# Neighbourhood attention: one head per step, or two heads side by side on halves of the array

### What is the reference?

```python
NA_HEADS, NA_HD = 8, 64
def row_block(r):                       # latent queries: 256 local keys with bias, 256 context keys
    ...
    s_loc = jnp.einsum('bqhd,bikhd->bhqik', q_r, k_b).astype(f32) + bias[None]
    s_loc = jnp.where(col_mask[:, None, :], s_loc, -jnp.inf).reshape(B, NA_HEADS, GRID_W, n_loc)
    s_ctx = jnp.einsum('bqhd,bchd->bhqc', q_r, kc).astype(f32)
    p = jax.nn.softmax(jnp.concatenate([s_loc, s_ctx], axis=-1), axis=-1).astype(v.dtype)
    o = jnp.einsum('bhqk,bkhd->bqhd', p[..., :n_loc], v_b.reshape(B, n_loc, NA_HEADS, NA_HD))
    return o + jnp.einsum('bhqc,bchd->bqhd', p[..., n_loc:], vc)
if ctx_out:                             # context queries: 256 context keys
    s = jnp.einsum('bqhd,bkhd->bhqk', qc * scale, kc).astype(f32)
    p = jax.nn.softmax(s, axis=-1).astype(vc.dtype)
    yc = jnp.einsum('bhqk,bkhd->bqhd', p, vc).reshape(B, -1, NA_W)
```

### Which lines change?

A unit is now a pair of heads, one stream and one tile of queries: 16 units in layer 0 and 8 in layer 1. A unit has two half-steps, and the order of events holds `2 * len(na_units) + 3` of them. In the first half-step PE forms the outputs of both heads of unit t-2 on every second unit (head 0 on columns 0 to 63, head 1 on 64 to 127 of bank 7), then the scores of both heads of unit t (head 0 from rows 0 to 63 into bank 4, head 1 from rows 64 to 127 into bank 5), then turns head 0 of unit t-1. In the second half-step it turns head 1. VectorE does both biases and maxima in the first half-step and both scalings in the second; ScalarE does both exponentials in the first. One copy takes the outputs of both heads. The probabilities and their turned form get another layout, and the buffer of the rotary products moves to the expert's output buffer, which is unused then.

```diff
--- before.py
+++ after.py
@@ -148,9 +148,8 @@
         V = U[:, 7, :].rearrange("p (i n) -> p i n", i=4)
         gates = U[:, 8, :].rearrange("p (d i n) -> p d i n", d=2, i=4)
         glaT = U[:, 8, :].rearrange("p (k t) -> p k t", k=8)
-        Pb = U[:, 9, 0:1024].rearrange("p (b n) -> p b n", b=2)
-        PT = U[:, 9, 1024:3072].rearrange("p (b j q) -> p b j q", b=2, j=4)
-        rtmp = U[:, 9, 3072:4096].rearrange("p (f n) -> p f n", f=2)
+        Pb = U[:, 9, 0:2048].rearrange("p (b h n) -> p b h n", b=2, h=2)
+        PT = U[:, 9, 2048:4096].rearrange("p (h j q) -> p h j q", h=2, j=4)
         S = U[:, 9, :].rearrange("p (d s e) -> p d s e", d=2, s=8)
         mT = U[:, 9, :].rearrange("p (k t) -> p k t", k=8)
         nv = U[:, 10, 0:2048].rearrange("p (i n) -> p i n", i=4)
@@ -184,6 +183,7 @@
         xcur = sb("token_block", [P, 256])
         xblk = sb("token_blocks", [P, SLOTS * 256])
         yblk = sb("output_blocks", [P, SLOTS * 256])
+        rtmp = yblk[:, 0:1024].rearrange("p (f n) -> p f n", f=2)
         yg = U[:, 4:6, :].rearrange("p a (b n) -> p (a b) n", b=4)
         z = U[:, 6, :].rearrange("p (i n) -> p i n", i=4)
         fin = U[:, 7, :].rearrange("p (i n) -> p i n", i=4)
@@ -342,7 +342,7 @@
 
         def na_units(l):
 
-            return [(h, s, i) for h in range(NH) for s in range(q_tiles(l) // 2) for i in range(2)]
+            return [(p, s, i) for p in range(NH // 2) for s in range(q_tiles(l) // 2) for i in range(2)]
 
         NA0 = [0, len(na_units(0))]
         GT0 = [0, GH * q_tiles(0)]
@@ -357,7 +357,7 @@
 
             tiles = [(chunk_index(l, n, j), i) for n, j in (("q", 0), ("k", 0), ("v", 0), ("v", 1))
                      for i in range(gemm_tiles(l, n))]
-            steps = len(na_units(l)) + 3
+            steps = 2 * len(na_units(l)) + 3
             slots = (len(tiles) - 4) * KT
             ev, t, k0 = [], 0, 0
             for n, tile in enumerate(tiles):
@@ -536,35 +536,41 @@
                     pe.wait_ge(acc_free["act"], EVAC[last][1])
                     turn_modulations(ps[:, bank, :], job_number(("ada", job[1], 4 * job[2]))[1]).then_inc(acc_ready, 1)
 
-            def na_step(l, t):
-
-                u0, units = NA0[l], na_units(l)
-                if t < len(units):
-                    h, s, i = units[t]
-                    hp, k0 = (h % 2) * HD, s * SEQ
-                    if u0 + t >= 2:
-                        pe.wait_ge(na_e, u0 + t - 1)
-                    nc.tensor.matmul(ps[:, 4 + t % 2, k0:TOK], nqT[hp:hp + HD, h // 2, (2 * s + i) * P:(2 * s + i + 1) * P],
-                                     nkT[hp:hp + HD, h // 2, k0:TOK], start=True, stop=True).then_inc(na_sc, 1)
-                if 0 <= t - 2 < len(units):
-                    h, s, i = units[t - 2]
-                    pe.wait_ge(na_p, u0 + t - 1)
-                    if u0 + t - 2:
-                        pe.wait_ge(na_tc, u0 + t - 2)
+            def na_step(l, e):
+
+                u0, units, (t, hd) = NA0[l], na_units(l), divmod(e, 2)
+                if hd == 0:
+                    if 0 <= t - 2 < len(units) and t % 2:
+                        p, s, i = units[t - 2]
+                        us = (u0 + t - 2) // 2
+                        pe.wait_ge(na_tc, 2 * (u0 + t - 1))
+                        if us >= 2:
+                            pe.wait_ge(na_oc, us - 1)
+                        for j in range(2 * s, 4):
+                            for o in range(2):
+                                h = 2 * p + o
+                                mm = nc.tensor.matmul(ps[HD * o:HD * o + HD, 7, us % 2 * 256:us % 2 * 256 + 256],
+                                                      nv[:, j, h * HD:(h + 1) * HD], PT[:, o, j, :],
+                                                      start=(j == 2 * s), stop=(j == 3), skip_group_check=True)
+                        mm.then_inc(na_o, 1)
+                    if t < len(units):
+                        p, s, i = units[t]
+                        if u0 + t:
+                            pe.wait_ge(na_e, 2 * (u0 + t))
+                        for o in range(2):
+                            mm = nc.tensor.matmul(ps[:, 4 + o, s * SEQ:TOK],
+                                                  nqT[HD * o:HD * o + HD, p, (2 * s + i) * P:(2 * s + i + 1) * P],
+                                                  nkT[HD * o:HD * o + HD, p, s * SEQ:TOK], start=True, stop=True)
+                        mm.then_inc(na_sc, 1)
+                if 0 <= t - 1 < len(units):
+                    p, s, i = units[t - 1]
+                    done = 2 * (u0 + t - 1) + hd
+                    pe.wait_ge(na_p, done + 1)
+                    if done:
+                        pe.wait_ge(na_tc, done)
                     for j in range(2 * s, 4):
-                        mm = turn(ps[:, 6, j * P:(j + 1) * P], Pb[:, (t - 2) % 2, j * P:(j + 1) * P])
+                        mm = turn(ps[:, 6, j * P:(j + 1) * P], Pb[:, (t - 1) % 2, hd, j * P:(j + 1) * P])
                     mm.then_inc(na_tp, 1)
-                if t - 3 >= 0 and (t - 3) % 2:
-                    h, s, i = units[t - 3]
-                    hs, hp = (t - 3) // 2, (h % 2) * HD
-                    pe.wait_ge(na_tc, u0 + t - 2)
-                    if u0 // 2 + hs >= 2:
-                        pe.wait_ge(na_oc, u0 // 2 + hs - 1)
-                    for j in range(2 * s, 4):
-                        mm = nc.tensor.matmul(ps[hp:hp + HD, 7, (hs % 2) * 256:(hs % 2) * 256 + 256],
-                                              nv[:, j, h * HD:(h + 1) * HD], PT[:, hs % 2, j, :],
-                                              start=(j == 2 * s), stop=(j == 3), skip_group_check=True)
-                    mm.then_inc(na_o, 1)
 
             def gla_head(l, h):
 
@@ -898,30 +904,32 @@
                 if todo.index(job) + 1 < len(todo):
                     load_ada(*todo[todo.index(job) + 1][1:])
 
-            def na_step(l, t):
-                u0, units = NA0[l], na_units(l)
-                if t < len(units):
-                    h, s, i = units[t]
-                    act.wait_ge(na_mx, u0 + t + 1)
-                    if u0 + t >= 2:
-                        act.wait_ge(na_tp, u0 + t - 1)
-                    nc.scalar.activation(Pb[:, t % 2, s * SEQ:TOK], ps[:, 4 + t % 2, s * SEQ:TOK], ACT.Exp,
-                                         bias=st[:, t % 4, 0:1], accum_out=st[:, t % 4, 1:2]).then_inc(na_e, 1)
-                if 0 <= t - 2 < len(units):
-                    h, s, i = units[t - 2]
-                    hs = (t - 2) // 2
-                    act.wait_ge(na_tp, u0 + t - 1)
-                    if u0 // 2 + hs >= 2:
-                        act.wait_ge(na_o, u0 // 2 + hs - 1)
-                    nc.scalar.activation(PT[:, hs % 2, 2 * s:4, i * P:(i + 1) * P],
+            def na_step(l, e):
+                u0, units, (t, hd) = NA0[l], na_units(l), divmod(e, 2)
+                if hd == 0 and 0 <= t - 2 < len(units) and t % 2:
+                    p, s, i = units[t - 2]
+                    us = (u0 + t - 2) // 2
+                    act.wait_ge(na_o, us + 1)
+                    nc.scalar.activation(naT[:, p, s * SEQ:s * SEQ + SEQ],
+                                         ps[:, 7, us % 2 * 256:us % 2 * 256 + 256], ACT.Copy).then_inc(na_oc, 1)
+                if 0 <= t - 1 < len(units):
+                    p, s, i = units[t - 1]
+                    us, done = (u0 + t - 1) // 2, 2 * (u0 + t - 1) + hd
+                    act.wait_ge(na_tp, done + 1)
+                    if us:
+                        act.wait_ge(na_o, us)
+                    nc.scalar.activation(PT[:, hd, 2 * s:4, i * P:(i + 1) * P],
                                          ps[:, 6, 2 * s * P:4 * P].rearrange("p (j q) -> p j q", q=P),
                                          ACT.Copy).then_inc(na_tc, 1)
-                if t - 3 >= 0 and (t - 3) % 2:
-                    h, s, i = units[t - 3]
-                    hs, hp = (t - 3) // 2, (h % 2) * HD
-                    act.wait_ge(na_o, u0 // 2 + hs + 1)
-                    nc.scalar.activation(naT[hp:hp + HD, h // 2, s * SEQ:s * SEQ + SEQ],
-                                         ps[hp:hp + HD, 7, (hs % 2) * 256:(hs % 2) * 256 + 256], ACT.Copy).then_inc(na_oc, 1)
+                if hd == 0 and t < len(units):
+                    p, s, i = units[t]
+                    for o in range(2):
+                        n = 2 * (u0 + t) + o
+                        act.wait_ge(na_mx, n + 1)
+                        if n >= 4:
+                            act.wait_ge(na_tp, n - 3)
+                        nc.scalar.activation(Pb[:, t % 2, o, s * SEQ:TOK], ps[:, 4 + o, s * SEQ:TOK], ACT.Exp,
+                                             bias=st[:, n % 4, 0:1], accum_out=st[:, n % 4, 1:2]).then_inc(na_e, 1)
 
             def load_table(j, function):
 
@@ -1138,21 +1146,24 @@
                                                              op0=ALU.mult, op1=ALU.add)
```

(31 more changed lines are left out.)

### What did one profiled run look like?

One profiled execution on the slowest core, in us unless ns is written; L12 is line 12 of the kernel. 1 busy time (PEld: TensorE's weight loads), 2 busy tenths in 40 slices (PEclk: granted clock), 3 DMA queues, 4 the chain that ended last, 5 costly groups with the idle time before them and its releaser, 6 DMA issues.

```text
span 2434.9 us, 42232 instructions
## 1 busy us (share of the span) xinstructions
PE 1989.3 (82%) x17422; PEld 1066.8 (44%) x17422; DVE 461.3 (19%) x1180; ACT 531.5 (22%) x1082; POOL 312.8 (13%) x607
## 2 busy tenths in 40 slices
PE   5899999999994699997787499999996558755662
PEld 3344445544442355554443344445785224422231
DVE  3113223421013011110000512324213000000002
ACT  2043233320003122221111206223302101110111
POOL 0110000000001333332222200000000212211112
PEclk9999999999997899999998599999998779887786
DMA  9975210132326499899996745111455999999982
GB/s 343 311 256 198 72 65 5 35 138 87 121 69 266 181 404 405 343 404 407 408 407 267 215 175 208 35 69 35 156 208 215 353 413 411 413 411 412 414 351 66
DMA packets 163817, 593.81 MB, mean 244 GB/s; under 512 B 33628, under 2 KB 36116, under 8 KB 147060
## 3 DMA queue, kind: packets, MB, share of 16 engines
q1 hardware_dynamic: 117492, 501.70, 53.0%
q0 software_dynamic: 25408, 48.43, 5.8%
q10 hardware_dynamic: 20800, 41.94, 4.8%
HBM read 558.86 MB, written 36.85 MB: 245 GB/s over the span
## 4 chain that ended last, share of the span: by engine, by line
PE 61%; DMA 26%; SPq 5%; DVE 3%; issue 2%; ACT 1%; POOL 1%; DVEq 0%; POOLq 0%; ACTq 0%
DMA units<-in_w 20%; PE ps L505 19%; PE ps L508 14%; PE ps L783 9%; SPq L410 5%; PE ps L792 5%; PE ps L487 3%; PE ps L517 2%; PE ps L547 2%; PE ps L605 2%; PE ps L564 2%; DMA units<-in_w_in 1%; DMA dispatched<-units,choice_slots 1%; PE ps L622 1%; DMA units<-in_w_ada 1%
## 5 line engine op out<-in xcount | busy, mean ns | idle before, releaser
L783 PE MATMUL ps<-units,expert_block 128*32 128x256 f32 x7808 | 483.6, 401 | 127.8 <-DMA units<-in_w 114.7
L505 PE MATMUL ps<-units 128*128 128x512 f32 (+1 forms) x1408 | 473.8, 499 | 13.5 <-ACT units L946 8.2
L783 PEld LDWEIGHTS ps<-units,expert_block 128*32 128x32 f32 x7808 | 259.8, 115 | 324.2 <-issue 185.2
L508 PE MATMUL ps<-units 128*128 128x512 f32 x800 | 374.7, 608 | 11.1 <-DMA units<-in_w_in 11.1
L505 PEld LDWEIGHTS ps<-units 128*128 128x128 f32 x1408 | 268.4, 191 | 216.7 <-issue 190.4
L792 PE MATMUL ps<-units,expert_block 128*32 128x256 f32 x3904 | 265.0, 417 | 89.6 <-DMA units<-in_w 89.6
L508 PEld LDWEIGHTS ps<-units 128*128 128x128 f32 x800 | 144.3, 191 | 182.6 <-issue 167.4
L1480 POOL DMA_DIRECT2D expert_out<-output_blocks x256 | 126.9, 496 | 715.9 <-DVE output_blocks L1397 677.0
L792 PEld LDWEIGHTS ps<-units,expert_block 128*32 128x32 f32 x3904 | 125.7, 118 | 197.9 <-DMA units<-in_w 100.7
L1468 POOL DMA_INDIRECT dispatched<-units,choice_slots x12 | 11.6, 963 | 1130.9 <-DVE choice_slots L1379 1127.9
L1475 POOL DMA_DIRECT2D token_blocks<-dispatched x288 | 142.8, 499 | 85.3 <-DMA dispatched<-units,choice_slots 27.8
(11 more groups left out here) (169 smaller groups left out, 1328.8 us busy)
## 6 DMA issues: line engine op xcount, KB each, us to landing
units<-in_w SPq DMA_DIRECT2D x128, 2048.0 KB, 26.0
units<-in_w SPq DMA_DIRECT2D x32, 4096.0 KB, 41.4
units<-in_w_in SPq DMA_DIRECT2D x26, 2048.0 KB, 8.0
units<-in_w_ada ACTq DMA_DIRECT2D x20, 2048.0 KB, 11.1
token_blocks<-dispatched POOLq DMA_DIRECT2D x288, 32.0 KB, 7.0
units<-in_w_ada SPq DMA_DIRECT2D x4, 2048.0 KB, 18.2
units<-in_w_bo_gla SPq DMA_DIRECT2D x4, 2048.0 KB, 8.9
units<-in_w_out SPq DMA_DIRECT2D x4, 2048.0 KB, 7.8
```

Source lines behind the costliest of these rows:

```text
L505: mm = nc.tensor.matmul(ps[:, i, 0:N], w[:, k, i * P:(i + 1) * P], src[:, k, 0:N], start=(k == 0), stop=(k == kk - 1), skip_group_check=True)
L508: mm = nc.tensor.matmul(ps[:, BANK[cix, i], :], hT[:, k, i * P:(i + 1) * P], w[:, k, :], start=(k == 0), stop=(k == kk - 1), skip_group_ch ...
L783: mm = nc.tensor.matmul(ps[32 * q:32 * q + 32, 1 + half, 0:2 * P].rearrange("s (w n) -> s w n", w=2), xbT[:, k % 2, k // 2, :], WG[e % 2][ ...
```

### How fast was the old version?

| what | before |
|---|---|
| time, median of 3 runs | 2436.73 us (2434.94 to 2443.63) |
| profiled execution: time, span | 2436.46 us, 2434.9 us |
| PE busy | 1989.3 us (82%) |
| PE weight loads busy | 1066.8 us (44%) |
| VectorE busy | 461.3 us (19%) |
| ScalarE busy | 531.5 us (22%) |
| chain that ended last | PE 61%, DMA 26% |
| granted TensorE clock, mean | 0.911 |

### Did it help?

Run time went down by 1.7%.

The kernel after takes 2394.68 us (median of four runs, 2390.63 to 2397.11) where the kernel before takes 2436.69 us (four runs, 2434.94 to 2443.63): a ratio of 0.9825, 95% interval 0.9806 to 0.9844, 42 us less. The predicted time was 2397 us.

A forecast was written before the change was run, and what follows sets the result against it. The prediction took TensorE (PE) to bound attention; 17 us from scores, 17 from outputs, 17 from fewer row-half visits and 2 from output groups made 53 at best, less 13, giving 2397 us, range 2384 to 2418.

The forecast's parts named there:

- The stage is bound by PE: Two stretches of layer 0's attention: PE busy 40.00 of 40 us, so PE time removed should shorten the program.
- One head's scores hidden behind the other's: Attention scores, both layers: one member of each pair hidden, 16*0.85 + 8*0.43 = 17 us.
- One head's outputs hidden behind the other's: Attention outputs: half of 80 products of 256 columns hidden, 40*0.43 = 17 us.
- Fewer visits from full-array work to half-array work: Attention on PE: row-half visits fall from 48 to 24 at about 0.7 us, 17 us; fewer output groups, 2 us.
- 13 us taken off: Deducted from the at-best sum of 53 us for imperfect overlap and bursts of a pair's scores, softmax and turning.
- the burst mostly fits in the two half-steps: Attention softmax: scaling ends near 4.6 us after the scores; the next turning comes two half-steps later, some 5.5 us.
- The sum: Whole program: at best 53 us gained, less 13 taken off, giving 2397 us.
- The way to a slower kernel: Row halves don't overlap and PE waits about 2 us in each of 24 units: 2450 us; slower given 0.03.

### Why was the prediction right?

The forecast was 2397 us, 40 us less than before; measured were 2394.68 us, 42 us less. The main cause is the one it named: two heads' half-array products run at the same time on TensorE, which bounds this stage. Its mechanism held; two of its terms were mis-sized and nearly cancel, so that it came within 3 us of the measured time is partly luck. Below, a layer's stretch is the time from its first scores to the first product of the next stage. With the same schedule but nothing left to run at once, both heads' scores on the same rows and both heads' outputs on the same columns, the attention stretches of the two layers took 270.8 us, against 241.4 with the change and 282.9 before. In layer 1, where nothing else disturbs, 13.6 of the 18.4 us gained came from that.

- **The stage is bound by PE, so its time is the program's.** Right, but for the waits in layer 0 that come below. From the first to the last scores of layer 1, PE is busy all of the time, 91.7 us before and 71.5 us after. The two stretches shrank by 41.5 us, about the whole gain.
- **One head's scores hidden behind the other's, 17 us, from the length of a pass.** Right. With both heads' scores from the same rows a 512-column pair took 1.91 us instead of 1.06, a 256-column pair 1.05 instead of 0.63: 16*0.85 + 8*0.42 = 17 us. The rows that the forecast went by didn't show that row halves overlap. They do so fully: the two heads' 512-column scores take 1.06 us, where one head's took 1.05 before.
- **One head's outputs hidden behind the other's, 17 us.** Right. Sixteen passes take 1.88 us, and 3.60 us on one column half; eight take 1.01 and 1.87: 8*1.72 + 4*0.86 = 17 us.
- **Fewer visits from full-array work to half-array work, 19 us (0.7 us for each of 24 fewer visits for scores, and 2 us for output groups).** Mechanism right, size too large. With nothing left to run at once, layer 1's stretch is 4.8 us shorter than before, and layer 0's 7.3 us, though it waits 2.1 us more for modulation weights: 14 us in all. Over 24 fewer visits for scores and 12 fewer for outputs that is 0.39 us each. Putting 7 more visits into layer 1, by turning a head between the two scores, cost 0.39 us each as well. So the 24 visits for scores are worth about 9 us and not 17, the 12 for outputs about 5 and not 2. The step that failed is how 0.7 was read from the trace of before. There the last weight load of the projections ahead of a step's scores comes at 305.08 us, one more would have come at 305.51, and the scores' load comes at 306.02; the 0.51 us between were counted as lost. But PE was still working off the last projection pass: five passes of 0.43 us from 303.79 last until 305.94.

```profile
303.79 2.31 PE L508 MATMUL ps<-units 128*128 128x512 f32 x5
...
306.03 0.70 PE L547 MATMUL ps<-units 64*128 64x256 f32 x2
```

Only the 0.09 us up to the scores at 306.03, and the 0.20 us by which the scores then took longer than their work (0.63 us for 0.43), were lost up to there. The Trainium skill, TensorEngine Tiling (Array Packing), section Tiling Modes, says that changing the tiling mode drains the engine, while changing only the tile doesn't. The trace agrees: the scores' load comes only after the projections' last pass, a visit costs 0.39 us, and the second head of a pair, which is another tile of the same mode, adds 0.01 us (1.06 against 1.05).
- **13 us taken off, for imperfect overlap and for bursts of softmax work.** The size was about twice too large and the reason wrong. The overlap is full, and PE waits for nothing in the softmax chain after the change; the forecast that the burst mostly fits in the two half-steps held. What took time back, in layer 0 only, wasn't foreseen. The faster stage reaches the modulation products before their 2 MB weight chunks: PE waits 5.5 us instead of 1.8, and the product groups behind the two waits take 3.18 and 3.19 us instead of 1.95. With half-sized chunks the stretch was 8.4 us shorter with 0.3 us of waits left. As 1.8 us of waits were there before the change, some 7 us (8.4 less 1.5) are new. The forecast had looked at two windows of layer 0, 260 to 340 us, where DMA is at 12 to 15%. The start of the same stage in the kernel before looks otherwise, with DMA at 63% and PE busy for 23.15 of 25 us:

```profile
195.00:220.00 25.00, 23.15 (x130) 10.30 (x132) 8.84 (x29) 5.84 (x16) 0.00 (x0) 1.00 0.63 231
```

- **The sum.** 34 us at once, 14 for visits, less 7 for the waits and the clock: 41 us, where the stretches show 41.5. The forecast's 53 less 13 came so near because two errors, 5 us too much for visits and 6 us too much taken off, nearly cancel.
- **The way to a slower kernel, row halves that don't overlap and PE held up behind rotary work on VectorE.** Neither happened. In the kernel after, the list of PE's waits in layer 0 names besides the modulation weights 1.3 us before the next stage's first product and 1.5 us at turnings that are not attention's (of modulations, and behind the last projection), as much as before the change.

### What carries over to other kernels?

When heads or blocks of 64 fill only half of the array, put two of them on opposite halves and issue them side by side: where PE bounds the stage, as here, one of the two is free, and the gain is its passes times the length of a pass. Group such work, since every visit from full-array work cost about 0.4 us here, and take that figure from the end of the last pass, not from a late weight load. Then look at what the faster stage now reaches too early: here PE's waits for 2 MB loads, and the lower clock behind them, took back 7 of 48 us. So look at the windows of the stage where DMA is busy, not only at the quiet ones.

### What did the runs show of the hardware?

- Two products on different column halves need not alternate. With all of head 0 ahead of all of head 1, eight passes took 1.02 us, as with alternating heads (1.01), and sixteen 2.80 us, against 1.88 alternating and 3.60 on one half. At 0.215 us a pass (0.43 us for 512 columns, halved) the 0.80 us saved against one half are about four passes of the later head that ran beside the earlier one's last; in the group of eight, all four did (0.85 us saved against the 1.87 us on one half).
- A wait of PE for modulation weights was sometimes followed by a stretch at lower clock and sometimes not. In the kernel after, the granted clock is 0.72 and 0.60 in the two stretches that hold the product groups behind its waits of 3.06 and 2.40 us:

```profile
205.00:211.00 6.00, 5.38 (x73) 3.95 (x74) 0.86 (x3) 0.40 (x2) 0.00 (x0) 0.72 0.17 27
...
260.00:264.00 4.00, 3.76 (x65) 3.26 (x66) 0.00 (x0) 0.28 (x1) 0.00 (x0) 0.60 0.01 4
```

A mean of 0.60 lies between the two levels, 1.2 and 2.4 GHz, mostly at the lower. The length of the wait alone doesn't decide: with both heads' scores on the same rows 2.28 us of waiting were followed by a product group of 1.95 us at full clock, with outputs head by head as well 2.25 us by one of 3.49 us; and with outputs head by head alone 2.33 us by one of 1.96 us, where 2.40 us in the kernel after were followed by 3.19 us. What decides stays open.
